# Sample-cache bytes cast from DRAM to DRAM during the prompt stage, and loaded without a cast in the sample stage

### What is the reference?

```python
def _sample_mixer(x, cache_a, caches_b, ...):
    qa, ka, va, qb, kb, vb, ga, gb = _project(x, w_in)      # and rotary positions
    # A: window 128, 8 query heads on 2 key heads, with sinks
    k_all = concat([cache_a[:, :, 0], ka], axis=1); v_all = concat([cache_a[:, :, 1], va], axis=1)
    p = _sink_softmax(where(mask, einsum('nqkgd,nskd->nkgqs', qa, k_all) * SCALE, NEG), sink)
    oa = einsum('nkgqs,nskd->nqkgd', p, v_all)
    # B: 3 groups of 4 heads, (window, dilation) = (128,1), (512,4), (2048,16)
    for (win, dil), cache in zip(B_DIL, caches_b):
        k_all = concat([cache[:, :, 0], kb_g], axis=1); v_all = concat([cache[:, :, 1], vb_g], axis=1)
        idx = maximum(qpos - dil * arange(win // dil) - (PAST_LEN - lb), 0)
        s = einsum('nqhd,nqjhd->nhqj', qb_g, k_all[:, idx]) * SCALE
        p, lse = _softmax_lse(s); out = einsum('nhqj,nqjhd->nqhd', p, v_all[:, idx])
    # outputs of the groups merged by their denominators
```

### Which lines change?

- While `proj_attn` runs, GpSimd issues 58 transfers from DRAM to DRAM that cast to bf16: the values of a and b1, and for b2 and b3 the rows that are needed, split into keys (24 of 32) and values (32). Two are issued in each of the steps 15 to 31, one in each of the steps 32 to 55.
- From step 38 on, one action in each step, GpSimd casts the keys of a, of b1 and of the first 8 sequences of b2 straight into SBUF, into the room of `wD`, `QKD` and `VD` that is free by then; it zeroes `Qsp` in five parts and builds `Qd` by a multiplication with a 0/1 mask over the halves of the partitions, then `Qsp`.
- `attn_sample` has no casting loads of caches. SyncE loads the bf16 copies, 2 KB in a row for each partition of b2 and b3; the key ring has 16 buffers, the value ring 10 pairs.

```diff
+    K.kv_scr = {nm: [nc.dram_tensor("%s_%s" % (nm, w), [NS, 128, 4, 256], BF16).ap() for w in ("k", "v")] for nm in ("cb2", "cb3")}
+    K.v_a = nc.dram_tensor("ca_v", [NS, 128, 128], BF16).ap()
+    K.v_0 = nc.dram_tensor("cb1_v", [NS, 128, 256], BF16).ap()
+    K.qch = [0, 1, 2, 3, 4, 5, 9, 10, 13, 14]
...
+    QKD = A.alloc([4, ND, 128], BF16)
+    VD = A.alloc([ND, 260], BF16)
+    end_d = A.off
     wN = A.alloc([8, 1536], BF16)
...
+    A.at(8 * NT * 2)
+    K.Qsp = A.alloc([10, NS, 32], BF16)
+    K.Qd = A.alloc([10, 128], BF16)
+    K.KA = A.alloc([NS, 128], BF16)
+    K.K0 = A.alloc([NS, 256], BF16)
+    K.Kd = [A.alloc([4, 256], BF16) for _ in range(8)]
+    assert A.off <= end_d
...
                 pool.dma_start(out=W[:, :, c0:c0 + n], in_=I[name].rearrange("(kc p) n -> p kc n", p=128)[:, :, c0:c0 + n]).then_inc(sem, 16)
+
+            casts = [("cb2", n, 0) for n in range(8, NS)] + [("cb3", n, 0) for n in range(NS)] + [("cb2", n, 1) for n in range(NS)] + [("cb3", n, 1) for n in range(NS)]
+            NCAST = len(casts) + 2
+
+            def cast_next(x):
+                if x < 2:
+                    src, dst = (I["ca"][:, :, 128:256], K.v_a) if x == 0 else (I["cb1"][:, :, 256:512], K.v_0)
+                    pool.dma_start(out=dst, in_=src).then_inc(d_kv, 16)
+                    return
+                nm, n, v = casts[x - 2]
+                pool.dma_start(out=K.kv_scr[nm][v][n], in_=I[nm][n].rearrange("(m r) c -> m r c", r=4 if nm == "cb2" else 16)[:, 0:4, 256 * v:256 * v + 256]).then_inc(d_kv, 16)
+
+            def prepare(x):
+                if x == 0:
+                    pool.wait_ge(p_pj, max(pc["i"] for pc in pieces if pc.get("W") is wD) + 1)
+                    pool.wait_ge(p_pv, 32)
+                    pool.wait_ge(p_s, 64)
+                    pool.dma_start(out=K.KA[:, :, :], in_=I["ca"].rearrange("n m c -> m n c")[:, :, 0:128]).then_inc(d_pre, 16)
+                elif x == 1:
+                    pool.dma_start(out=K.K0[:, :, :], in_=I["cb1"].rearrange("n m c -> m n c")[:, :, 0:256]).then_inc(d_pre, 16)
+                elif x < 10:
+                    pool.dma_start(out=K.Kd[x - 2][:, :, :], in_=I["cb2"][x - 2].rearrange("(m r) c -> m r c", r=4)[:, 0:4, 0:256]).then_inc(d_pre, 16)
+                elif x < 15:
+                    pool.memset(K.Qsp[:, 2 * (x - 10):2 * (x - 10) + 2, :, :], 0.0).then_inc(o_qz, 1)
+                elif x == 15:
+                    pool.wait_ge(d_hv, 16)
+                elif x < 26:
+                    pc_ = x - 16
+                    if x == 16:
+                        pool.wait_ge(o_qz, 5)
+                        for q in range(4):
+                            pool.wait_ge(d_q[q], 16 * ((n_sample_r + 3 - q) // 4))
+                    for j in range(2):
+                        pool.tensor_tensor(out=K.Qd[:, pc_, :].rearrange("p (g k j t) -> p g k j t", k=4, j=2, t=4)[:, :, :, j, :],
+                                           in0=QS[:, K.qch[pc_], :].rearrange("p (k g t) -> p g k t", g=4, t=4),
+                                           in1=halves[:, 0, j:j + 1].unsqueeze(2).unsqueeze(3).to_broadcast([128, 4, 4, 4]), op=MUL).then_inc(o_qd, 1)
+                elif x < 36:
+                    pc_ = x - 26
+                    if x == 26:
+                        pool.wait_ge(o_qd, 20)
+                    base = K.Qsp[:, pc_, 0:4, 0:8]
+                    spread = bass.AP(tensor=base.tensor, offset=base.offset, ap=[base.ap[0], [32, 4], [136, 4], [1, 8]])
+                    pool.tensor_copy(out=spread, in_=K.Qd[:, pc_, :].rearrange("p (g k x) -> p g k x", k=4, x=8)).then_inc(o_qd, 1)
 
...
+                if 15 <= s < STEP_S2:
+                    cast_next(2 * (s - 15))
+                    cast_next(2 * (s - 15) + 1)
+                elif s >= STEP_S2 and 34 + s - STEP_S2 < NCAST:
+                    cast_next(34 + s - STEP_S2)
+                if s >= STEP_N + 1:
+                    prepare(s - STEP_N - 1)
...
-    A.at(0)
-    KA = A.alloc([NS, 128], BF16)
-    K0 = A.alloc([NS, 256], BF16)
+    KR, VR = 16, 10
+    KA, K0, Qsp, Qd = K.KA, K.K0, K.Qsp, K.Qd
+    A.at(8 * NT * 2 + 25088 + 8 * 2048)
+    Kd = K.Kd + [A.alloc([4, 256], BF16) for _ in range(KR - 8)]
     VA = A.alloc([NS, 128], BF16)
     V0 = A.alloc([NS, 256], BF16)
-    KR, VR = 8, 8
-    Kd = [A.alloc([4, 256], BF16) for _ in range(KR)]
     Vd = [A.alloc([2, 4, 256], BF16) for _ in range(VR)]
-    Qsp = A.alloc([10, NS, 32], BF16)
-    Qd = A.alloc([10, 128], BF16)
...
+            def load_k(i):
+                if i >= KR:
+                    sp.wait_ge(p_sc, U_0 + i - KR + 1)
+                sp.dma_start(out=Kd[i % KR][:, :, :], in_=K.kv_scr["cb2" if i < NS else "cb3"][0][i % NS]).then_inc(d_kd[i % KR], 16)
+
+            for i in range(8, 24):
+                load_k(i)
+            sp.dma_start(out=VA[:, :, :], in_=K.v_a.rearrange("n m c -> m n c")).then_inc(d_va, 16)
+            sp.dma_start(out=V0[:, :, :], in_=K.v_0.rearrange("n m c -> m n c")).then_inc(d_v0, 16)
+
+            def load_v(n):
+                if n >= VR:
+                    sp.wait_ge(p_pv, n - VR + 1)
+                for gi, nm in enumerate(("cb2", "cb3")):
+                    sp.dma_start(out=Vd[n % VR][:, gi, :, :], in_=K.kv_scr[nm][1][n]).then_inc(d_vd[n % VR], 16)
+
+            for i in range(24, 2 * NS):
+                load_k(i)
+                if i % 2:
+                    load_v((i - 25) // 2)
+            for n in range(4, NS):
+                load_v(n)
+
         @block.gpsimd
         def _(pool):
-            pool.dma_start(out=KA[:, :, :], in_=I["ca"].rearrange("n m c -> m n c")[:, :, 0:128]).then_inc(d_ka, 16)
-            pool.dma_start(out=K0[:, :, :], in_=I["cb1"].rearrange("n m c -> m n c")[:, :, 0:256]).then_inc(d_k0, 16)
             pool.dma_start(out=smb[:, 0, :], in_=I["smb"][:, :]).then_inc(d_m, 16)
-            pool.memset(Qsp[:, :, :, :], 0.0)
-            pool.memset(Qd[:, :, :], 0.0).then_inc(o_qz, 1)
-
-            def load_k(i):
-
-                if i >= KR:
-                    pool.wait_ge(p_sc, U_0 + i - KR + 1)
-                src = I["cb2"] if i < NS else I["cb3"]
-                pool.dma_start(out=Kd[i % KR][:, :, :],
-                               in_=src[i % NS].rearrange("(m r) c -> m r c", r=(4 if i < NS else 16))[:, 0:4, 0:256]).then_inc(d_kd[i % KR], 16)
-
-            for i in range(4):
-                load_k(i)
-            pool.wait_ge(o_qz, 1)
-            for pc in range(10):
-                for j in range(2):
-                    p0 = j * 64
-                    pool.tensor_copy(out=Qd[p0:p0 + 64, pc, :].rearrange("p (g k j t) -> p g k j t", k=4, j=2, t=4)[:, :, :, j, :],
-                                     in_=QS[p0:p0 + 64, qch[pc], :].rearrange("p (k g t) -> p g k t", g=4, t=4)).then_inc(o_qs, 1)
-            for pc in range(10):
-                pool.wait_ge(o_qs, 20)
-                pool.tensor_copy(out=spread(pc), in_=Qd[:, pc, :].rearrange("p (g k x) -> p g k x", k=4, x=8)).then_inc(o_qs, 1)
-            for i in range(4, 2 * NS):
-                load_k(i)
-            pool.dma_start(out=VA[:, :, :], in_=I["ca"].rearrange("n m c -> m n c")[:, :, 128:256]).then_inc(d_va, 16)
-            pool.dma_start(out=V0[:, :, :], in_=I["cb1"].rearrange("n m c -> m n c")[:, :, 256:512]).then_inc(d_v0, 16)
-            for n in range(NS):
-                if n >= VR:
-                    pool.wait_ge(p_pv, n - VR + 1)
-                for gi, (src, r_) in enumerate(((I["cb2"], 4), (I["cb3"], 16))):
-                    pool.dma_start(out=Vd[n % VR][:, gi, :, :], in_=src[n].rearrange("(m r) c -> m r c", r=r_)[:, 0:4, 256:512]).then_inc(d_vd[n % VR], 16)
 
         @block.tensor
...
-                if g == "A":
-                    pe.wait_ge(d_ka, 16)
-                elif g == "g0":
-                    pe.wait_ge(d_k0, 16)
-                else:
-                    i = ns[0] + (NS if g == "g2" else 0)
-                    pe.wait_ge(d_kd[i % KR], 16 * (i // KR + 1))
+                i = ns[0] + (NS if g == "g2" else 0)
+                if g in ("g1", "g2") and i >= 8:
+                    pe.wait_ge(d_kd[i % KR], 16 * (i // KR + (1 if i % KR >= 8 else 0)))
...
-            pe.wait_ge(o_qs, 30)
```

More of the change, by code:

```diff
@@ L86, in _consts @@
     return dict(ident=np.eye(128, dtype=np.float32), maskr=np.ascontiguousarray(maskr),
-                smb=np.ascontiguousarray(smb), rope=_rope_tables())
+                smb=np.ascontiguousarray(smb), rope=_rope_tables(), halves=np.kron(np.eye(2), np.ones((64, 1))).astype(np.float32))
 def _prep_weights(w_in, w_br_a, conv_w, conv_b, ln):
@@ L111 @@
     ("convw", [128, NJ, 3]), ("convb", [128, NJ]), ("ln", [4, D]), ("lncol", [128, 4, 8]), ("sinkb", [1, 8]),
-    ("ident", [128, 128]), ("maskr", [128, 3, 128]), ("smb", [128, 768]), ("sinkr", [128, 4]), ("rope", [128, 49, 2, 96]),
```

(15 more changed lines are left out.)

### Where does the old version spend its time?

The page is one execution under the profiler, slowest core; times in us unless marked ns, Lnnn a source line. Parts: engine busy times, 40 slices in busy tenths (PEclk is TensorE's granted clock), DMA queues, the critical chain, the costliest instruction groups (busy, mean ns, idle before and its releaser), DMA issues. The chain is left out here.

```text
span 1469.5 us, 25392 instructions; the slowest of 8 cores (1452.9 to 1469.5 us)
## 1 busy us (share of the span) xinstructions
PE 1149.0 (78%) x7522; PEld 586.8 (40%) x7522; DVE 683.5 (47%) x1373; ACT 620.1 (42%) x1212; POOL 454.7 (31%) x696
## 2 busy tenths in 40 slices
PE   3789988888727611795959588469999999989997
PEld 2457644444323311342424243334444444444443
DVE  0346567777632200133242425326666666626665
ACT  1457536666612301235352534435555555521111
POOL 2424445555464432115152432522222212000000
PEclk9989999999759655696979889679999999999999
DMA  9985643233299996933030100165657444024331
GB/s 147 142 147 142 162 119 64 62 66 64 60 111 127 140 147 138 176 49 115 0 116 0 65 30 15 44 73 62 76 69 86 47 42 41 5 82 143 115 115 58
DMA packets 187030, 127.16 MB, mean 87 GB/s; under 512 B 107878, under 2 KB 168530, under 8 KB 186834
## 3 DMA queue, kind: packets, MB, share of 16 engines
q0 software_dynamic: 111120, 64.70, 32.8%
q1 hardware_dynamic: 75778, 60.85, 15.6%
HBM read 141.09 MB, written 28.10 MB: 115 GB/s over the span
## 5 line engine op out<-in xcount | busy, mean ns | idle before, releaser
L1575 PE MATMUL psum<-arena 128*128 128x512 bf16 (+1 forms) x1760 | 316.8, 343 | 0.0
L1575 PEld LDWEIGHTS psum<-arena 128*128 128x128 bf16 x1760 | 148.7, 98 | 168.0 <-issue 3.2
L569 PE MATMUL psum<-arena 128*128 128x512 bf16 (+3 forms) x952 | 209.8, 358 | 6.7 <-ACT arena L667 4.8
L1592 PE MATMUL psum<-arena 128*128 128x512 bf16 (+1 forms) x748 | 164.9, 384 | 4.3 <-DVE arena L1672 3.3
L1684 DVE SCALAR_TENSOR_TENSOR arena<-arena 128x512 f32<-128x512 f32 x88 | 66.1, 751 | 128.0 <-ACT arena L1647 119.9
L569 PEld LDWEIGHTS psum<-arena 128*128 128x128 bf16 (+1 forms) x952 | 95.0, 117 | 74.8 <-issue 24.0
L1398 DVE TENSOR_TENSOR arena<-psum,arena 128x512 f32<-128x512 f32 (+1 forms) x80 | 44.5, 593 | 169.6 <-PE psum L1296 163.6
L661 ACT ACTIVATE arena<-psum,arena 128x256 bf16<-128x256 f32 (+1 forms) x320 | 117.0, 460 | 5.3 <-DVE arena L788 5.3
L1592 PEld LDWEIGHTS psum<-arena 128*128 128x128 bf16 (+1 forms) x748 | 74.2, 99 | 94.0 <-issue 8.9
L788 DVE TENSOR_REDUCE arena<-psum 128x2 f32<-128x512 f32 (+1 forms) x160 | 90.4, 607 | 39.6 <-PE psum L619 39.0
L1639 ACT COPY arena<-psum 128x512 f32<-128x512 f32 x88 | 51.6, 587 | 123.8 <-PE psum L1575 100.1
(11 more groups left out here) (199 smaller groups left out, 1700.4 us busy)
## 6 DMA issues: line engine op xcount, KB each, us to landing
arena<-cb POOLq DMA_DIRECT2D x64, 256.0 KB, 12.7
arena<-wup POOLq DMA_DIRECT2D x44, 256.0 KB, 5.1
arena<-xp SPq DMA_DIRECT2D x16, 512.0 KB, 3.8
h_scr<-arena POOLq DMA_DIRECT2D x16, 512.0 KB, 3.0
arena<-h_scr SPq DMA_DIRECT2D x16, 512.0 KB, 4.1
y_p<-arena SPq DMA_DIRECT2D x16, 512.0 KB, 2.9
arena<-wdn POOLq DMA_DIRECT2D x11, 512.0 KB, 8.0
cb_p<-arena SPq DMA_DIRECT2D x21, 256.0 KB, 2.4
```

The costliest lines, as they stand in the source:

```text
L569: ins = pe.matmul(bank(pc["i"] % 2, pc["n"], 0, 0, pc["ntok"]), pc["x"](kc), pc["W"][:, kc, pc["c0"]:pc["c0"] + pc["n"]], start=(kc == 0), ...
L1575: ins = pe.matmul(bank(2 * (c % 4) + part, TT_), wu[j % 3][:, kc, part * 128:(part + 1) * 128], hTv[:, kc, t0:t0 + TT_], start=(kc == 0), ...
L1592: ins = pe.matmul(bank(b0 + hf, 512, 0, 0, n), gT[:, j, s0:s0 + n], Wd[:, j, hf * 512:(hf + 1) * 512], start=(j == 0), stop=(j == NJ - 1))
```

### What were the times without the change?

| | |
|---|---|
| time, median of 3 runs | 1469.27 us (1463.2 to 1597.73) |
| profiled execution | 1471.02 us |
| its span, slowest core (5) | 1469.5 us |
| spans of the 8 cores | 1452.9 to 1469.5 us |
| granted TensorE clock, core 5 | 0.889 |
| busy: PE, DVE, ACT, POOL | 1149.0, 683.5, 620.1, 454.7 us |
| DMA, mean over the span | 87 GB/s |

### What happened to the run time?

The edit cost 1.5% of the run time.

| | before | after |
|---|---|---|
| time, median | 1469.33 us | 1490.71 us (1487.12 to 1493.09, 4 runs) |
| ratio | | 1.0147, 95% interval 1.0119 to 1.0174 |
| profiled execution | 1471.02 us | 1491.95 us |
| span of its slowest core | 1469.5 us (core 5) | 1490.4 us (core 1) |
| `proj_attn` ends, median of the 8 cores | 407.6 us | 500.7 us |

The last three lines are read from the first transfer that SyncE issues in `attn_sample` and the first in `mix_ln1` on each core. The kernel became 1.5% slower: the sample stage gained 75.5 us, the prompt stage lost 93.1 us.

A forecast was written before the change was run, and what follows sets the result against it. The prediction took the sample stage to be bound by its casting loads; 1469 us less 70 us gained there plus 37 us lost in the prompt steps, where DMA queues saturate, gave 1436 us, range 1395 to 1480 us.

The forecast's parts named there:

- The gain: Sample stage: without casting loads and query building it takes about 90 us in place of 160, 70 us gained.
- start and key groups: Sample stage after the change: about 5 us to start and 52 us of key groups, 47 us of them TensorE work.
- the softmax: Sample stage: the softmax stays unchanged at 12 us.
- the price in the prompt steps: Prompt stage: casts and early key loads add DMA work there, a loss of about 37 us.
- 1.6 us more for a step: Prompt steps 15 to 31, two casts in each: an average of 1.6 us more in each of 17 steps.
- 10 us, for the ten early key loads: Prompt steps 38 to 47: 1 us more in each of these ten steps.
- the queues saturate: Prompt steps 15 to 47: two casts in a step of about 3.6 us, at a DMA share already 0.63.
- 180 us as free: Prompt stage, 95 to 410 us: DMA engines have some 180 us free, against an estimated 130 us of added work.
- late transposes: Prompt steps: transposes landed after 8.9 us beside early casting loads, 2.4 us later; some 3 us of slack per dilated piece.
- The rival that was named: Steps 15 to 55: transposes stay about 9 us, steps take 6 us, loss about 105 us; slower by over 2%: 0.12.

### Why was the prediction wrong?

**The gain was right.** The forecast was 70 us from the sample stage, by taking the casting loads and the query building out of it. The stage fell from 158.1 to 82.6 us, 75.5 us; TensorE's waits for value loads fell from 42.9 to 2.8 us. Two terms missed and partly cancelled: start and key groups took 47 us (57 were forecast), the softmax 16 us (12).

**The step that failed is the price in the prompt steps.** It was put at 37 us and measured 93.1 us (the stage ended at 407.6 us before and at 500.7 us after, medians of the cores), so 1436 us was forecast and 1490.71 us came, slower in place of faster. It has two parts.

- In the 17 steps with two casts each (15 to 31) the forecast gave 1.6 us more for a step, 27 us in all. They took 127.3 us in place of 66.9 us (medians of the cores), 60.4 us more. On the slowest cores of the two profiles a step took 7.6 us in place of 4.0.
- From step 32 on it gave 10 us, for the ten early key loads alone: it had the casts come in steps 15 to 47 and put nothing for the 24 that are issued one to a step from 32 to 55. This part took 262.1 us in place of 226.1 us, 36.0 us more. With the key loads in place and those 24 casts left out it took 237.7 us, 11.6 us more, so the 10 us were right and the 24 us of the casts were missing. (Step 15 was reached 3.3 us earlier after the change, which makes 93.1 us of the sum.)

**What was mis-sized in the first part.** The forecast said that the queues saturate, but its 1.6 us have no working. Its own figures ask for more: two casts of 1.8 us are 3.6 us of DMA work, against 1.3 us that a step of 3.6 us has free at a share of 0.63, so 2.3 us are left over. The 1.8 us were low: they lean in part on 148 GB/s, the rate of prompt steps without any cast, and at the 133 GB/s of the casting loads a cast is 2.0 us. And the two casts of step 15 write 1.57 MB together, as much as six of the others. An estimate with these figures: 10.08 MB of casts at 133 GB/s are 76 us, the pipeline's own transfers had taken 0.63 of 68 us, 43 us, and the sum is 119 us where 129 us were measured. With one cast in each of these steps the same sum gives 82 us for 87 us measured.

**A low DMA share was not free room either.** The forecast counted 180 us as free from the share. In the steps from 37 on the share was 0.30, and a cast of 2 us fits into what that leaves of a step of 3.5 us. Yet 36 of these steps, with one cast in each and no other new transfer, took 171.1 us in place of 148.1, 0.6 us for each cast: the transposes landed after 4.6 us in place of 2.4. The query building is not it: with 52 casts left out and the building kept, these steps took 147.5 us. Nor is a share above 1 a loss by itself: with rows of 64 bytes in place of 1 KB the share was 1.44 while TensorE was busy for 23 of 25 us. The Trainium skill's page "DMA: Bandwidth & Descriptors", section "Issuing engines are not separate DMA queues", says that transfers issued by different engines run on the same 16 DMA engines and interleave. The trace agrees: GpSimd's casts made SyncE's transposes land after 8.8 us in place of 2.4.

**The main cause, shown.** The casts' bytes, moved while the prompt pipeline needs the DMA engines, made the kernel slower. With 52 of the 58 casts left out, the kernel took 1423.87 us (0.9717 of before) and the prompt stage ended at 432.9 us. With all 58 transfers still issued, and 52 of them with the same number of rows but a sixteenth of the bytes, it took 1431.19 us (0.9726) and the stage ended at 443.3 us; so GpSimd's issuing and the count of rows together make at most 10.4 of the 67.8 us that the 52 casts cost. Whether the bytes are held up in the DMA engines or in the DRAM behind them stays open. The remaining 25 us of the variant with 6 casts lie in two bursts, the first casts and the ten early key loads, where TensorE is busy for 12 to 13 of 25 us.

**How the loss reaches TensorE.** The forecast named late transposes. They were late, but in steps 15 to 31 most of TensorE's waits (37.2 us) go by the copy into three buffers for the rows that leave for the prompt caches, whose stores landed after 9.9 us in place of 3.0. This is no separate cause: with six such buffers the kernel took 1488.43 us (1.0158 of before against 1.0147), and TensorE waited 32.8 us for transposes in their place (8.9 us on the same core with three buffers). Of the 61 us by which the steps 15 to 31 grew on the slowest cores, 14 us are TensorE's own work: it was busy for 79.7 us in place of 66.0, at a granted clock of 0.82 in place of 1.00 in the stretch with these waits.

**The timing of the casts counts too.** The same 58 casts, one in each step from 37 on in place of two in each dilated one, gave 1449.19 us (0.9895, interval 0.9862 to 0.9929), faster than before: the prompt stage was 50.5 us longer, key loads included, and not 93.1. One in each step from 15 on gave 1455.88 us (0.9935). So the loss is not a fixed sum for the bytes. In the dilated steps each cast beyond the first six cost 0.6 us with one in a step and 1.6 us with two, and the rate was 182 GB/s with one and 160 GB/s with two. Why the rate falls stays open.

**The rival that was named came nearest, in part by luck.** The prediction gave 1504 us if transposes stay at about 9 us and steps take 6 us through steps 15 to 55. The transposes landed after 8.8 us in steps 15 to 31, and the steps took longer than that, 7.6 us; from step 32 on the loss was smaller (36.0 us), and the two errors cancel. The loss of 1.5% lies within 2%, which had a chance of 0.36; the range, up to 1480 us, rested on the price of 37 us.

### What carries over to other kernels?

Before moving transfers under another stage, add the time that the stage's own transfers take (share times length) and the time of the new ones, at the rate that such transfers show where they run alone and fill the queues (here 133 GB/s). Where the sum is longer than the stretch, expect at least the sum: the estimate was 119 us here for 129 us measured. That held for casts that read rows of 1 KB, in two variants; it is no law of the chip. Where the sum is shorter there is still a price, since every small transfer of a pipeline that is chained by waits lands later. The rate of the stage before does not serve as a limit: at its 64 GB/s a 256 KB cast would have added 4.1 us to each step from 37 on, where 0.6 us were measured. Deeper rings move the wait to the next transfer. Spread such bulk transfers thin, as a cast cost 1.6 us with two in a step and 0.6 us with one. Measure the stretch that takes them in by itself, apart from the one that they leave.

### What did the runs show that was not expected?

- A rise of the DMA share from 0.64 to 1.36 came with a rate of 158 and 160 GB/s, while a share of 1.21 came with 182 GB/s when half as many casts ran in the same steps. The share adds up the time of both queues' packets (83.8% and 51.2%), and does not show how much more can be moved.
- The share tells little of the cost either: transfers with 64-byte rows kept the software queue at 77.3% of the 16 engines with 0.20 MB in 25 us, at a total share of 1.44, with TensorE busy for 23 of the 25 us.
- The plain loads of 256 KB that replace the casting ones came at 193 GB/s in the key groups (with the 0.73 share), against 133 GB/s at a share of 1.16 for the casting loads of the kernel before.
